# Expert layer of a diffusion trunk: steps of 512 columns of F, gate and up units apart, four blocks turned at a time

## The edit

A step is now 512 columns of F, seven a job. Its units are G0, G1 (gate columns, two halves of D) and U0, U1 (up columns), each loaded by one DMA with rows of 2 KB, where a unit before was two DMAs with rows of 1 KB; a job still has 42 units. Gate and up have a PSUM bank each. The two down units of step st-1 stand behind G1 and behind U1 of step st. The product `he` is one 128x512 buffer, turned in four blocks behind G0 of the next step; the cuts `ht_hi` and `ht_lo` are 128x512. The last turn of a job follows U1 and the gather.

```diff
-STEPS = F_EXP // 256
+STEPS = F_EXP // 512
 ORDER = []
 for _st in range(STEPS):
-    ORDER += [("A", _st), ("B", _st)] + ([("D", _st - 2)] if _st >= 2 else [])
-ORDER += [("D", STEPS - 2), ("D", STEPS - 1)]
+    _down = [("D", _st - 1, i) for i in range(2)] if _st else []
+    ORDER += [("G", _st, 0), ("G", _st, 1)] + _down[0:1] + [("U", _st, 0), ("U", _st, 1)] + _down[1:2]
+ORDER += [("D", STEPS - 1, 0), ("D", STEPS - 1, 1)]
 JU = len(ORDER)
...
-        he = [moe(f"he{i}", [P, 256], F32) for i in range(2)]
-        sge = [moe(f"sge{i}", [P, 256], F32) for i in range(2)]
-        ht_hi = [moe(f"ht_hi{i}", [P, 2, P], F32R) for i in range(2)]
-        ht_lo = [moe(f"ht_lo{i}", [P, 2, P], F32R) for i in range(2)]
+        he = moe("he", [P, 512], F32)
+        sge = moe("sge", [P, 512], F32)
+        ht_hi = [moe(f"ht_hi{i}", [P, 4, P], F32R) for i in range(2)]
+        ht_lo = [moe(f"ht_lo{i}", [P, 4, P], F32R) for i in range(2)]
...
@@ -525,22 +526,20 @@
             n_jobs = eng.value_load(jobs[0:1, 0:1], min_val=NE, max_val=JOBS)
             with eng.Fori(0, n_jobs) as j:
                 expert = eng.value_load(jobs[0:1, bass.ds(j + 1, 1)], min_val=0, max_val=NE - 1)
-                for n, (kind, st) in enumerate(ORDER):
+                for n, (kind, st, half) in enumerate(ORDER):
                     slot = raw_m[n % RAW_M]
 
                     eng.wait_ge(lo_dve, HALVES + j * JU + n - RAW_M + 1)
                     if kind == "D":
-                        src = ed_src[bass.ds(expert, 1), st * 256:(st + 1) * 256, :]\
+                        row = st * 512 + half * 256
+                        src = ed_src[bass.ds(expert, 1), row:row + 256, :].rearrange("e (k p) n -> p (e k) n", p=P)
+                        dst = slot[:].rearrange("p (k n) -> p k n", k=2)
+                    else:
+                        w = eg_src if kind == "G" else eu_src
+                        src = w[bass.ds(expert, 1), half * 512:(half + 1) * 512, st * 512:(st + 1) * 512]\
                             .rearrange("e (k p) n -> p (e k) n", p=P)
-                        eng.dma_start(slot[:].rearrange("p (k n) -> p k n", k=2), src)\
-                           .then_inc(rawm_in[n % RAW_M], 32)
-                    else:
-                        k0 = 0 if kind == "A" else 512
-                        dst = slot[:].rearrange("p (k h n) -> p k h n", k=4, h=2)
-                        for half, w in enumerate((eg_src, eu_src)):
-                            src = w[bass.ds(expert, 1), k0:k0 + 512, st * 256:(st + 1) * 256]\
-                                .rearrange("e (k p) n -> p (e k) n", p=P)
-                            eng.dma_start(dst[:, :, half, :], src).then_inc(rawm_in[n % RAW_M], 16)
+                        dst = slot[:].rearrange("p (k n) -> p k n", k=4)
+                    eng.dma_start(dst, src).then_inc(rawm_in[n % RAW_M], 32)
             eng.wait_ge(sem("fin_done"), 4)
             for t in range(2):
                 eng.dma_start(out[0, t * P:(t + 1) * P, :], fin[:, t, :]).then_inc(sem("stored"), 16)
@@ -884,16 +883,16 @@
                     eng.wait_ge(sem("xg_hi_done"), half + 1)
                     gather(j, h2_lo, half)
             with eng.Fori(0, n_jobs) as j:
-                def down(n, st):
+                def down(n, st, i):
 
                     eng.wait_ge(lo_dve, HALVES + j * JU + n + 1)
                     eng.wait_ge(sem("ht_lo_done"), j * STEPS + st + 1)
                     for half in range(2):
                         for t2 in range(2):
                             w = slice(t2 * D + half * 512, t2 * D + half * 512 + 512)
-                            ins = passes(pj[2 + half][:], ht_hi[st % 2][:, t2, :], ht_lo[st % 2][:, t2, :],
+                            ins = passes(pj[2 + half][:], ht_hi[st % 2][:, 2 * i + t2, :], ht_lo[st % 2][:, 2 * i + t2, :],
                                          mw_hi[n % HL_M][:, w], mw_lo[n % HL_M][:, w],
-                                         st == 0 and t2 == 0, st == STEPS - 1 and t2 == 1)
+                                         (st, i, t2) == (0, 0, 0), (st, i, t2) == (STEPS - 1, 1, 1))
                     ins.then_inc(unit_used, 1)
 
                 def turn(st):
@@ -901,44 +900,47 @@
                     eng.wait_ge(sem("he_done"), j * STEPS + st + 1)
                     if st >= 2:
                         eng.wait_ge(sem("ht_lo_done"), j * STEPS + st - 1)
-                    for t2 in range(2):
-                        ins = eng.transpose(mi[st % 2][:, t2 * P:(t2 + 1) * P], he[st % 2][:, t2 * P:(t2 + 1) * P],
-                                            ident[:])
+                    for c in range(4):
+                        ins = eng.transpose(mi[st % 2][:, c * P:(c + 1) * P], he[:, c * P:(c + 1) * P], ident[:])
                     ins.then_inc(sem("turned"), 1)
 
-                eng.wait_ge(sem("xg_cut"), 2 * j + 2)
-                for n, (kind, st) in enumerate(ORDER):
-                    if kind == "D":
-                        if st == STEPS - 2:
-
-                            for half in range(2):
-                                eng.wait_ge(sem("xg_hi_done"), 2 * j + 3 + half)
-                                gather(j + 1, h2_lo, half)
-                            turn(STEPS - 1)
-                        down(n, st)
-                        continue
+                def up_or_gate(n, kind, st, half):
+
                     eng.wait_ge(lo_dve, HALVES + j * JU + n + 1)
-                    if kind == "A" and st >= 2:
-                        eng.wait_ge(sem("he_done"), j * STEPS + st - 1)
+                    if kind == "G" and half == 0 and st:
+                        eng.wait_ge(sem("sge_done"), j * STEPS + st)
                     for k in range(4):
-                        kt = k + (0 if kind == "A" else 4)
-                        ins = passes(pj[st % 2][:], xg_hi[:, kt, :], xg_lo[:, kt, :],
+                        kt = 4 * half + k
+                        ins = passes(pj["GU".index(kind)][:], xg_hi[:, kt, :], xg_lo[:, kt, :],
                                      mw_hi[n % HL_M][:, k * 512:(k + 1) * 512],
                                      mw_lo[n % HL_M][:, k * 512:(k + 1) * 512],
                                      kt == 0, kt == KT - 1)
                     ins.then_inc(unit_used, 1)
-                    if kind == "B" and st >= 1:
+
+                eng.wait_ge(sem("xg_cut"), 2 * j + 2)
+                for n, (kind, st, half) in enumerate(ORDER):
+                    if kind == "D":
+                        down(n, st, half)
+                        if (st, half) == (STEPS - 2, 1):
+                            for i in range(2):
+                                eng.wait_ge(sem("xg_hi_done"), 2 * j + 3 + i)
+                                gather(j + 1, h2_lo, i)
+                        continue
+                    up_or_gate(n, kind, st, half)
+                    if (kind, half) == ("G", 0) and st:
                         turn(st - 1)
-                    if kind == "B" and st <= 1:
-                        if st == 0:
-                            eng.wait_ge(sem("ye_lo_done"), 2 * j + 2)
-                        scatter(j, 2 * st)
-                        scatter(j, 2 * st + 1)
-                    if (kind, st) == ("B", STEPS - 1):
-
+                    if (kind, st, half) == ("G", 0, 1):
+                        eng.wait_ge(sem("ye_lo_done"), 2 * j + 2)
+                        scatter(j, 0)
+                        scatter(j, 1)
+                    if (kind, st, half) == ("U", 0, 1):
+                        scatter(j, 2)
+                        scatter(j, 3)
+                    if (kind, st, half) == ("U", STEPS - 1, 1):
                         eng.wait_ge(sem("acc_done"), 4 * j + 8)
-                        for half in range(2):
-                            gather(j + 1, h2_hi, half)
+                        for i in range(2):
+                            gather(j + 1, h2_hi, i)
+                        turn(STEPS - 1)
 
             eng.wait_ge(sem("ye_lo_done"), n_jobs * 2 + 2)
             eng.wait_ge(sem("xg_cut"), n_jobs * 2 + 2)
@@ -1292,25 +1294,23 @@
 
                 def turned_hi(st):
                     eng.wait_ge(sem("turned"), j * STEPS + st + 1)
-                    copy(ht_hi[st % 2][:].rearrange("p a n -> p (a n)"), mi[st % 2][:, 0:256])\
-                        .then_inc(sem("ht_hi_done"), 1)
+                    copy(ht_hi[st % 2][:].rearrange("p a n -> p (a n)"), mi[st % 2][:]).then_inc(sem("ht_hi_done"), 1)
 
                 for n in range(HL_M):
                     cut_job_hi(n)
                 scaled_hi(j)
-                for n, (kind, st) in enumerate(ORDER):
-                    if kind == "B":
+                for n, (kind, st, half) in enumerate(ORDER):
+                    if (kind, half) == ("G", 1):
                         eng.wait_ge(unit_used, HALVES + j * JU + n + 1)
-                        if st >= 2:
```

(35 more changed lines are left out.)

## The program it belongs to

```python
D_MODEL, SEQ, N_EXPERTS, TOP_K, D_EXPERT = 1024, 256, 8, 2, 3584

def swiglu(h, wg, wu, wd):
    return jnp.einsum('bnf,fd->bnd', jax.nn.silu(jnp.einsum('bnd,df->bnf', h, wg)) * jnp.einsum('bnd,df->bnf', h, wu), wd)

def moe_swiglu(h, router, wg, wu, wd):
    logits = jnp.einsum('bnd,de->bne', h, router).astype(jnp.float32)
    top_v, top_i = lax.top_k(logits, TOP_K)
    probs = jax.nn.softmax(top_v, axis=-1)
    gates = jnp.sum(jax.nn.one_hot(top_i, N_EXPERTS, dtype=jnp.float32) * probs[..., None], axis=-2).astype(h.dtype)
    y = jnp.zeros_like(h)
    for e in range(N_EXPERTS):
        y = y + gates[..., e:e + 1] * swiglu(h, wg[e], wu[e], wd[e])
    return y
```

## The kernel as it stood

| | before |
|---|---|
| median time, 3 runs | 2422.6 us (2420.44 to 2423.66) |
| profiled execution: time / span | 2423.39 / 2421.4 us |
| TensorE (PE) busy | 2267.5 us, 94% |
| VectorE (DVE) busy | 1554.6 us, 64% |
| ScalarE (ACT) busy | 1266.7 us, 52% |
| expert units cut (`mw_lo`) | 378 x 2292 ns |
| DMA, mean | 231 GB/s |
| mean granted TensorE clock | 0.960 |

### Its profile

The page is one execution under the profiler, slowest core; times in us unless marked ns, Lnnn a source line. Parts: engine busy times, 40 slices in busy tenths (PEclk is TensorE's granted clock), DMA queues, the critical chain, the costliest instruction groups (busy, mean ns, idle before and its releaser), DMA issues.

```text
span 2421.4 us, 30709 instructions
## 1 busy us (share of the span) xinstructions
PE 2267.5 (94%) x11204; PEld 1854.5 (77%) x11204; DVE 1554.6 (64%) x1555; ACT 1266.7 (52%) x1325; POOL 63.7 (3%) x78
## 2 busy tenths in 40 slices
PE   4999999889999996989869999999999999999997
PEld 2678887657777784889757888888888888888885
DVE  2236735433333225556548888888888888888886
ACT  2433352342222225535427777777777777777774
POOL 0410000000000001300000000000000000000000
PEclk8999999989999997989959999999999999999999
DMA  6441326424454322324439999999999999999992
GB/s 240 164 150 62 103 93 235 139 98 162 159 173 169 100 96 70 106 68 157 142 104 320 367 343 369 341 369 340 369 340 370 341 368 340 367 343 366 344 367 99
DMA packets 432025, 560.24 MB, mean 231 GB/s; under 512 B 14992, under 2 KB 369872, under 8 KB 431696
## 3 DMA queue, kind: packets, MB, share of 16 engines
q1 hardware_dynamic: 426032, 550.19, 67.0%
q10 hardware_dynamic: 5632, 6.93, 0.8%
q0 software_dynamic: 288, 2.10, 0.3%
HBM read 551.82 MB, written 7.34 MB: 231 GB/s over the span
## 4 chain that ended last, share of the span: by engine, by line
PE 47%; DVE 2%; issue 2%; ACT 1%; DVEq 0%; ACTq 0%
PE pj L578 14%; PE pj L580 14%; PE pj L579 14%; PE mi L863 2%; PE mi L905 1%; PE mi L876 1%; DVE ye_lo L1765 1%; PE mi L877 0%; PE mi L842 0%; PE mi L821 0%; PE mi L659 0%; ACT ye_hi L980 0%; DVE one_hot L1742 0%; PE pj L951 0%; PE mi L958 0%
## 5 line engine op out<-in xcount | busy, mean ns | idle before, releaser
L1778 DVE TENSOR_TENSOR mw_lo<-raw_m,mw_hi 128x2048 fp32r<-128x2048 f32 x378 | 865.9, 2292 | 113.8 <-ACT mw_hi L980 104.5
L980 ACT ACTIVATE mw_hi<-raw_m 128x2048 fp32r<-128x2048 f32 x378 | 724.3, 1917 | 176.3 <-PE pj L580 175.4
L1335 DVE TENSOR_TENSOR w_lo<-raw,w_hi 128x1024 fp32r<-128x1024 f32 (+1 forms) x180 | 218.7, 1216 | 444.4 <-ACT w_hi L980 444.2
L578 PE MATMUL pj<-mw_hi,xg_hi 128*128 128x512 f32 x1008 | 393.6, 390 | 3.0 <-DVE mw_lo L1778 3.0
L578 PE MATMUL pj<-h_hi,w_hi 128*128 128x512 f32 (+1 forms) x928 | 356.9, 385 | 40.8 <-DVE h_lo L1441 25.3
L580 PE MATMUL pj<-mw_hi,xg_lo 128*128 128x512 f32 x1008 | 393.4, 390 | 0.0
L579 PE MATMUL pj<-mw_lo,xg_hi 128*128 128x512 f32 x1008 | 393.3, 390 | 0.0
L580 PE MATMUL pj<-h_hi,w_lo 128*128 128x512 f32 (+1 forms) x928 | 344.7, 371 | 0.0
L579 PE MATMUL pj<-h_lo,w_hi 128*128 128x512 f32 (+1 forms) x928 | 344.3, 371 | 0.0
L980 ACT ACTIVATE w_hi<-raw 128x1024 fp32r<-128x1024 f32 (+1 forms) x180 | 188.4, 1047 | 287.2 <-PE pj L580 225.5
L578 PEld LDWEIGHTS pj<-h_hi,w_hi 128*128 128x128 f32 x928 | 180.5, 195 | 104.6 <-issue 39.6
(11 more groups left out here) (243 smaller groups left out, 2556.8 us busy)
## 6 DMA issues: line engine op xcount, KB each, us to landing
raw_m<-in_moe_w_gate SPq DMA_DIRECT2D x252, 512.0 KB, 4.7
raw_m<-in_moe_w_up SPq DMA_DIRECT2D x252, 512.0 KB, 5.8
raw_m<-in_moe_w_down SPq DMA_DIRECT2D x126, 1024.0 KB
ada_raw<-in_ada_w SPq DMA_DIRECT2D x41, 1024.0 KB, 7.5
raw<-in_w_in SPq DMA_DIRECT2D x40, 1024.0 KB
raw<-in_ffn_w_gate SPq DMA_DIRECT2D x11, 1024.0 KB
raw<-in_ffn_w_up SPq DMA_DIRECT2D x11, 1024.0 KB
raw<-in_w_out SPq DMA_DIRECT2D x8, 1024.0 KB
```

What stands on the lines that cost most here:

```text
L578: eng.matmul(dst, ah, bh, start=first, stop=False)
L980: return eng.activation(dst, src, func, **kw)
L1335: tt(slot_of(w_lo, h), raw_half(h), slot_of(w_hi, h), ALU.subtract).then_inc(lo_dve, 1)
L1778: tt(mw_lo[n % HL_M][:], raw_m[n % RAW_M][:], mw_hi[n % HL_M][:], ALU.subtract).then_inc(lo_dve, 1)
```

## A guess before measuring

TensorE was taken to bound the experts. To 2422.6 us it added 119 for waits on ht_lo and 6 for each job's last turn, less 5 for cheaper turns: 2543 us, 8 times in 10 within 2518 to 2562.

## Measured

Change in run time: +8.4%.

The kernel after takes 2628.47 us (median of 4, 2614.41 to 2630.1), the kernel before 2421.52 us in the same comparison. The ratio is 1.0841, with a 95% interval of 1.0802 to 1.088. The profiled execution took 2627.27 us, with a span of 2625.5 us, 204 us longer than before.

What follows compares the result with a forecast made beforehand.

Steps and rivals of the forecast that it cites:

- What sets the time: In the experts TensorE sets the time, busy 119.7 of 120 us; larger DMA rows are worth nothing.
- The chain to ht_lo: After G0, VectorE cuts the third successor before ht_lo, done at about +5.2 us; D0, due at +3.1, waits 2.1 us.
- the restart: At D0 after its wait, TensorE restarting with an unhidden weight load may cost 0.1 us more.
- The last turn of a job: Directly behind U1 and the gather, it waits for he behind another cut, some 0.7 us: 6 us.
- the cheaper turns: In the experts, half as many turns, each of four blocks, may give back some 5 us in all.
- 54 x 2.2 = 119 us: Six D0 waits a job, nine jobs, each 2.2 us with the restart, add 119 us.

## Review

### Why the prediction was wrong

The direction was right and the size was not: 2543 us, within 2518 to 2562, was forecast, and 2628.47 us measured, where 120 us of loss had been expected and 207 came (2628.47 against 2421.52).

**The main cause.** TensorE, which sets the time in the experts, has to wait for `ht_lo`, the low part of the turned product, 54 times, because ScalarE and VectorE cut the third unit ahead before it, and the down unit that needs it comes only one unit after the turn. With that order of cuts exchanged on both engines, and all else of the change kept, the kernel took 2424.35 us against 2423.38 of before, a ratio of 1.0006 (0.9995 to 1.0016). The loss has two parts:

| part | per wait or job | nine jobs |
|---|---|---|
| TensorE stands still, 1.98 us, and the first distance after it is 0.31 in place of 0.23 us | 2.06 x 6 = 12.4 us a job | 111 us |
| half clock behind each wait | 1.60 x 6 = 9.6 us a job | 86 us |
| the rest, as with the cuts exchanged (124.38 against 124.05 us a job) | 0.33 us a job | 3 us |
| sum | 22.3 us of the 22.65 measured | 200 us of 204 |

**What sets the time: right.** The prediction said that TensorE bounds the experts, and that larger DMA rows are worth nothing. With everything of the change but the order of the cuts kept, the time was that of before (ratio 1.0006), so the larger rows won nothing.

**The chain to ht_lo: right.** The prediction counted `ht_lo` done at 5.2 us behind the end of the first gate unit (G0), and the first down unit (D0) due at 3.1; the trace has 5.05 and 3.21, and a wait of 1.98 us where 2.1 was forecast. With the restart the term was 2.2 us, and 2.06 was measured: 111 us in place of 119.

**The last turn of a job and the cheaper turns: right in size.** A wait of 0.7 us a job for `he` was forecast, 6 us in all. The timeline of the kernel after has it behind the gather:

```profile
1701.05 1.90 PE L862 MATMUL mi<-one_hot,h_hi 128*128 x16
1703.44 0.66 PE L904 MATMUL mi<-ident,he 128*128 128x128 f32 x4 [0.49 <-DVE he L1792]
```

From the first of the sixteen gather matmuls to the turn it is 2.39 us. In the kernel before, the same sixteen delay the next matmul by 1.82 (1636.55 to 1638.37), so the wait is 0.57 us a job, 5 us in all (the idle column shows less, because the modelled ends overlap it). A turn of four blocks with the unit behind it takes 3.19 us with the cuts exchanged, so the turn costs 0.47 us, against 2 x 0.27 before: 0.07 saved, 7 times a job, some 4 us in all, where 5 were forecast.

**The step that failed: "54 x 2.2 = 119 us".** It priced a wait by its own length. The matmuls around it went in at 0.227 us each, as if the granted clock stayed at 1.00 whatever TensorE did. Each wait of 1.98 us was followed by 3.4 us at a clock of 0.51, and lost 1.60 us more: 54 x 1.60 = 86 us, the term that was missing. When nine matmuls filled the wait, with `ht_lo` as late as before, the kernel took 2542.87 us, 86 us less, with the clock at 1.00; that is the forecast's own time of 2543, since it is the case that the forecast had priced: a delay of about 2.1 us at full clock. That it agrees to the microsecond is chance, as each term was off a little. The profile page of the kernel before had a warning on it:

```profile
PE   4999999889999996989869999999999999999997
...
PEclk8999999989999997989959999999999999999999
```

In the two slices where PE's digit is 6 (the sixteenth and the twenty-first, both ahead of the experts), the clock digit is 7 and 5, and in the slices beside them it is 9. Its timeline has a clear case, ahead of the experts:

```profile
784.76 0.63 PE L578 MATMUL pj<-hid_hi,w_hi 128*128 128x512 f32 x1 [3.02 <-issue]
785.19 0.63 PE L579 MATMUL pj<-hid_lo,w_hi 128*128 128x512 f32 x1
```

After 3.02 us of idle time matmuls of 512 columns, which had come 0.23 us apart ahead of it, come 0.43 us apart for 3.4 us. So the half clock behind a stop was in the trace of the kernel before, and the sum gave it nothing.

**What remains open.** A wait of 0.28 us, 54 times, left the clock at 1.00 (2446.86 us with VectorE's order alone exchanged). So did the wait for `ye_lo` in each job of the kernel before, here with the clock of 1.00 in the earlier trace rows:

```profile
1653.86 0.39 PE L580 MATMUL pj<-mw_hi,xg_lo 128*128 128x512 f32 x1
1654.55 0.38 PE L876 MATMUL mi<-scat,ye_hi 128*128 x1 [0.30 <-DVE ye_lo L1765]
```

The start comes 0.69 us behind the last one in place of 0.227, a wait of 0.46 us. The wait of about 0.57 us for `he`, once a job, left the clock at 1.00 too, with both cuts exchanged. A wait of 1.98 us brought the fall 54 times out of 54. Where between 0.57 and 1.98 us it begins was not tried. The remaining 0.33 us a job was not taken apart.

### What to carry to other kernels

When a change makes a saturated TensorE wait, price the wait twice: its length, and the stretch at half clock that it may bring, which here cost 1.60 us on top of 1.98. The timeline of the kernel before can show the second price: look for a stop of TensorE and at the distances between its matmuls behind it. When a product is consumed sooner after it is made than before, go through each engine's program order between the two; what stands ahead of the short urgent cut is worth more than the width of the step. Here two blocks of code exchanged on two engines gave 204 us back (2424.35 in place of 2628.47 us).

### What the runs showed of the hardware

- TensorE's clock fell after the wait and not in it: the windows show 1.00 in the 1.98 us of the wait and in the 1.2 us behind it, then 0.51 for 3.4 us with the matmuls running without a pause, then 0.99.
- A filled wait can be cheaper than an empty one: with 486 more matmuls of 512 columns, whose results nobody reads, the kernel took 2542.87 in place of 2628.47 us.
- With rows of 2 KB in place of 1 KB the same 352 GB/s took a DMA share of 0.96 in place of 1.03 over 1100 us of the experts (the kernel with both cuts exchanged against the kernel before). No wait of TensorE was for a transfer, so this moved no time.
